# Hyena chains on their own PSUM banks, head 0's projection woven with the last filter block, output projection's first two tiles staggered

**Trace summary.** One profiled execution on the slowest core, in us unless ns is written; L12 is line 12 of the kernel. 1 busy time (PEld: TensorE's weight loads), 2 busy tenths in 40 slices (PEclk: granted clock), 3 DMA queues, 4 the chain that ended last, 5 costly groups with the idle time before them and its releaser, 6 DMA issues.

```text
span 3114.0 us, 42078 instructions; the slowest of 8 cores (3075.8 to 3114.0 us)
## 1 busy us (share of the span) xinstructions
PE 2734.2 (88%) x14666; PEld 1437.1 (46%) x14904; DVE 1400.9 (45%) x2854; ACT 982.1 (32%) x1989; POOL 297.2 (10%) x408
## 2 busy tenths in 40 slices
PE   5787699998677777599999988999999999999898
PEld 2444344444344444345555443555555555544343
DVE  4556646566556565522222255555555555400102
ACT  3444445555222212111111133444444444300101
POOL 2223200000112222100000000000000000000000
PEclk9877799999888888799999999999999999999999
DMA  9773256564633334043333642333333333576977
GB/s 191 148 142 101 74 101 105 94 124 82 130 75 65 65 77 97 14 82 61 62 61 75 147 147 98 55 68 55 68 55 68 55 68 55 114 128 114 198 143 211
DMA packets 58638, 301.50 MB, mean 97 GB/s; under 512 B 5995, under 2 KB 17803, under 8 KB 27836
## 3 DMA queue, kind: packets, MB, share of 16 engines
q0 software_dynamic: 31536, 208.88, 38.7%
q1 hardware_dynamic: 26892, 89.91, 8.8%
HBM read 470.88 MB, written 36.75 MB: 163 GB/s over the span
## 4 chain that ended last, share of the span: by engine, by line
PE 73%; DVE 12%; DMA 5%; issue 5%; ACT 4%; POOL 1%; DVEq 0%; ACTq 0%; SPq 0%; POOLq 0%
PE pb L1642 24%; PE pb L1722 10%; PE pb L1523 9%; PE pb L1050 8%; PE pb L1324 5%; PE pb L1531 4%; PE pb L819 2%; PE pb L1416 2%; PE pb L1569 2%; DMA xg0x<-xmd 2%; DVE ocv0x L1285 2%; PE pb L880 1%; PE pb L1450 1%; PE pb L757 1%; DMA kscr<-Kst 1%
## 5 line engine op out<-in xcount | busy, mean ns | idle before, releaser
L1642 PE MATMUL pb<-h,ring 128*128 128x512 bf16 (+1 forms) x4141 | 762.2, 344 | 19.0 <-DVE h L805 8.9
L1642 PEld LDWEIGHTS pb<-h,ring 128*128 128x128 bf16 x4224 | 414.8, 98 | 365.4 <-issue 17.4
L1050 PE MATMUL pb<-ring,hT 128*128 128x512 bf16 x1241 | 289.6, 386 | 16.7 <-ACT Gn L1071 12.8
L1523 PE MATMUL pb<-hT,ring 128*128 128x512 bf16 (+1 forms) x1504 | 282.3, 344 | 1.7
L1324 PE MATMUL pb<-hT,ring 128*128 128x512 bf16 (+1 forms) x1128 | 241.8, 371 | 10.4 <-DVE modT L768 5.7
L1722 PE MATMUL pb<-ring,actB 128*128 128x512 bf16 x979 | 223.5, 382 | 5.9 <-DMA ring<-wdn 4.8
L1523 PEld LDWEIGHTS pb<-hT,ring 128*128 128x128 bf16 x1536 | 150.6, 98 | 128.2 <-issue 2.5
L1050 PEld LDWEIGHTS pb<-ring,hT 128*128 128x128 bf16 x1280 | 123.7, 99 | 154.3 <-issue 26.1
L1324 PEld LDWEIGHTS pb<-hT,ring 128*128 128x128 bf16 x1152 | 119.5, 105 | 118.0 <-issue 46.5
L1569 PE MATMUL pb<-ring,merged 128*128 128x512 bf16 x625 | 143.4, 388 | 19.7 <-DVE h L798 11.7
L1651 ACT ACTIVATE uraw<-pb 128x512 f32<-128x512 f32 (+1 forms) x264 | 137.5, 521 | 70.8 <-DVE ob L1285 32.8
(11 more groups left out here) (407 smaller groups left out, 3669.3 us busy)
## 6 DMA issues: line engine op xcount, KB each, us to landing
ring<-wada POOLq DMA_DIRECT2D x48, 1024.0 KB, 14.0
ring<-wup POOLq DMA_DIRECT2D x44, 1024.0 KB, 8.0
ring<-wdn POOLq DMA_DIRECT2D x40, 1024.0 KB, 9.8
ring<-wqkvg POOLq DMA_DIRECT2D x16, 1024.0 KB, 16.9
ring<-wmg POOLq DMA_DIRECT2D x16, 1024.0 KB, 8.2
kscr<-Kst SPq DMA_DIRECT2D x8, 1280.0 KB
ring<-whyA POOLq DMA_DIRECT2D x8, 1024.0 KB, 11.2
ring<-wmb POOLq DMA_DIRECT2D x16, 512.0 KB, 8.9
```

What stands on the lines that cost most here:

```text
L1050: S.op("pe", lambda e: e.matmul(pbank[bank][:, :], hT[:, kc, ti * 128:(ti + 1) * 128], wv[:, kc % 8, :], start=(kc == 0), stop=(kc == 15)) ...
L1523: S.op("pe", lambda e: e.matmul(pbank[b0 + i_][:, 0:n_], wg[:, kc, i_ * 128:(i_ + 1) * 128], hT[:, kc, c0:c0 + n_], start=(kc == 0), stop= ...
L1642: S.op("pe", lambda e: e.matmul(ps, wv[:, kc, p * 128:(p + 1) * 128], h2[:, kc, c0:c0 + n_], start=(kc == 0), stop=(kc == 15)), r=wb + [h2 ...
```

**Starting point.**

| | us |
|---|---|
| time, median of 3 runs | 3112.95 |
| time of the profiled execution | 3115.03 |
| span of its slowest core (core 2) | 3114.0 |
| PE busy | 2734.2 (88%) |
| DVE busy | 1400.9 (45%) |
| ACT busy | 982.1 (32%) |
| POOL busy | 297.2 (10%) |

**Task.**

```python
def token_mixer(h, ...):
    proj = h @ w_in
    hy = dwconv3(proj[..., :o_ret], hy_short_w)
    x1, x2, v_h = jnp.split(hy, 3, axis=-1)
    kf = hyena_filter_fft(L, ...)            # MLP, envelope, normalised, rfft
    z = x1 * fftconv(v_h, kf[:, 0], hb[0])
    y_hy = x2 * fftconv(z, kf[:, 1], hb[1])
    q, k, v, g = jnp.split(proj[..., o_ret:o_gate], 4, axis=-1)
    ...
    o_f, r_f = ret_chunk_scan(q, k, v, gamma[0], s0[:, 0])
    o_b, r_b = ret_chunk_scan(q[:, ::-1], k[:, ::-1], v[:, ::-1], gamma[1], s0[:, 1])
    ...
    merged = g_hy * (y_hy @ w_br_hy) + g_ret * (y_ret @ w_br_ret)
    return merged @ w_out, (r_f, r_b)

def block(x, ...):
    h = rmsnorm(x, g_pre_m) * (1.0 + scale_m) + shift_m
    m, st = token_mixer(h, ...)
    x = x + gate_m * rmsnorm(m, g_post_m)
    h = rmsnorm(x, g_pre_f) * (1.0 + scale_f) + shift_f
    a, b = jnp.split(dwconv3(h @ ffn_w_up, ffn_conv), 2, axis=-1)
    f = (gelu(a) * b) @ ffn_w_down
    return x + gate_f * rmsnorm(f, g_post_f), st
```

**Patch.**

- In f1 the norm matmul nrm of a tile is issued two steps behind its tile instead of one, with three habs buffers instead of two.
- The retention tables are made beside filter blocks 5 and 6 instead of beside the last; the last filter block f2(7) is woven with head 0's projection ret_A(0), which stood alone before. SBUF tiles move for it.
- The Hyena chain of the first order has banks 6, 7 and 2, that of the second order 4, 5 and 3, and the small part's transposes come one turn later.
- Beside the last Hyena chain, the first four gate matmul groups of the merge are issued (ahead).
- In the output projection, tiles 0 and 1 do three of their four column blocks each before the fourth of either.
- modulate gives every third column chunk to POOL, also in the second use, instead of every other one in the first use.

```diff
-            S.op("pool" if which == 0 and g < 2 and kc % 2 else "dve", lambda e: e.tensor_scalar(dst[:, kc, c0:c0 + n_], dst[:, kc, c0:c0 + n_], vec[:, which, v, kc:kc + 1],
+            S.op("pool" if kc % 3 == 2 and (which == 1 or g < 2) else "dve", lambda e: e.tensor_scalar(dst[:, kc, c0:c0 + n_], dst[:, kc, c0:c0 + n_], vec[:, which, v, kc:kc + 1],
                                                   modT[:, sh0 + kc, v:v + 1], ALU.mult, ALU.add),
...
-            ha = habs[tt % 2]
+            ha = habs[tt % 3]
...
-            if tt >= 1:
-                nrm(tt - 1)
+            if tt >= 2:
+                nrm(tt - 2)
             yield
+        nrm(NT - 2)
         nrm(NT - 1)
...
-            b0 = (3, 1)[gt % 2]
+            b0 = (3, 5 if cb == 7 else 1)[gt % 2]
...
-    def tables():
-        for h in range(8):
+    def tables(heads):
+        for h in heads:
...
-    for cb in range(8):
-        if cb == 7:
-            mem.free(*xin, *xn)
-            q2 = Bump(mem, (R2, R2 + 20480))
-            msum = q2([128, 8, 128], F32, "msum", nb=8)
-            xi_bc = q2([128, 16, 128], F32, "xi", nb=8)
-            ropeC = q2([128, 8, 64], F32, "ropeC")
-            ropeS = q2([128, 8, 128], F32, "ropeS")
-            rct = mem.at(R2 + 20480, [128, 6, 128], F32, "rct")
-            et_ = mem.at(R2 + 23552, [128, 2, 128], F32, "et", nb=2)
+    for cb in range(7):
+        if cb == 4:
             S.dma("sp", rct[:], din["retc"], w=rct.b)
             S.dma("sp", ropeC[:], din["ropeC"], w=ropeC.b)
+        if cb == 6:
+            mem.free(xn[0])
+            ropeS = mem.at(R2 + 14336, [128, 8, 128], F32, "ropeS")
             S.dma("sp", ropeS[:], din["ropeS"], w=ropeS.b)
         m_, t_, g_ = plan_[cb]
-        jobs = [(f2(cb), 11), (side(m_, t_, g_), 4 * len(m_) + 4 * len(t_) + 4 * len(g_))]
-        if cb < 7:
-            jobs.append((f1(cb + 1), 11))
-        else:
-            jobs.append((tables(), 8))
+        jobs = [(f2(cb), 11), (side(m_, t_, g_), 4 * len(m_) + 4 * len(t_) + 4 * len(g_)), (f1(cb + 1), 11)]
+        if cb > 4:
+            jobs.append((tables(range(4 * cb - 20, 4 * cb - 16)), 4))
         weave(*jobs)
-    nrows = q2([32, 128], F32, "nrows")
-    S.dma("sp", nrows[:], nscr.rearrange("c (q p) -> (c q) p", p=128), r=NSCR, w=nrows.b)
-
-
-    mem.free(rct, et_)
-    p2.free()
-    p5.free()
-    pS.free()
-    p3.free()
-    w_open("R")
-
-    yretT = mem.at(R2 + 20480, [128, 8, T], BF16, "yret", nb=8)
-
+
+
+    PS = R4 + 4 * 8192
+    mem.free(*xin, h2T, xn[1], et_, rct, *Et, *hts, *w3s, *adec, *habs, s_bf[0], d_bf[0])
...
+    weave((f2(7), 11), (side((), (), (2,)), 4), (ret_A(0), 10))
+    p2.free()
+    p5.free()
+    pS.free()
+    p3.free()
+    w_open("R")
...
-    weave((ret_A(0), 11))
     S.op("pe", lambda e: e.matmul(pbank[6][:, 0:32], nrows[:], ident_f[0:32, 0:32], start=True, stop=True), r=nrows.b + [CB], w=PB(6))
     S.op("dve", lambda e: e.reciprocal(rn[:].rearrange("p a b -> p (a b)"), pbank[6][:, 0:32]), r=PB(6), w=rn.b)
     S.op("dve", lambda e: e.tensor_scalar(rnn[:], rn[:], -1.0, None, ALU.mult), r=rn.b, w=rnn.b)
     for h in range(7):
-        weave((ret_A(h + 1), 11), (ret_B(h), 13))
+        weave((ret_A(h + 1), 10), (ret_B(h), 13))
 
...
+        b0, b1, b2 = (4, 5, 3) if o_ else (6, 7, 2)
...
-                S.op("pe", lambda e: e.transpose(pbf(2)[:, (i * 2 + hf) * 128:(i * 2 + hf + 1) * 128], ab[:, hf, i * 128:(i + 1) * 128], ident_b[:]),
-                     r=[ab.b[hf], CB], w=PB(2), sig=(i == 3 and hf == 1))
-        S.op("act", lambda e: e.activation(abT[:, 0:4, :, :].rearrange("p a b c -> p (a b c)"), pbf(2)[:, :], AF.Copy), r=PB(2), w=[abT.b[0]])
-        for hf in range(2):
-            S.op("pe", lambda e: e.transpose(pbf(3)[:, hf * 128:(hf + 1) * 128], ab[:, hf, 512:640], ident_b[:]),
-                 r=[ab.b[2 + hf], CB], w=PB(3), sig=(hf == 1))
-        S.op("act", lambda e: e.activation(abT[:, 4, :, :].rearrange("p b c -> p (b c)"), pbf(3)[:, 0:256], AF.Copy), r=PB(3), w=[abT.b[1]])
+                S.op("pe", lambda e: e.transpose(pbf(b0)[:, (i * 2 + hf) * 128:(i * 2 + hf + 1) * 128], ab[:, hf, i * 128:(i + 1) * 128], ident_b[:]),
+                     r=[ab.b[hf], CB], w=PB(b0), sig=(i == 3 and hf == 1))
+        S.op("act", lambda e: e.activation(abT[:, 0:4, :, :].rearrange("p a b c -> p (a b c)"), pbf(b0)[:, :], AF.Copy), r=PB(b0), w=[abT.b[0]])
         yield
         for gp in range(3):
+            if gp == 0:
+                for hf in range(2):
+                    S.op("pe", lambda e: e.transpose(pbf(b2)[:, hf * 128:(hf + 1) * 128], ab[:, hf, 512:640], ident_b[:]),
+                         r=[ab.b[2 + hf], CB], w=PB(b2), sig=(hf == 1))
+                S.op("act", lambda e: e.activation(abT[:, 4, :, :].rearrange("p b c -> p (b c)"), pbf(b2)[:, 0:256], AF.Copy), r=PB(b2), w=[abT.b[1]])
             if gp < 2:
                 gts = (2 * gp, 2 * gp + 1)
                 for si in range(2):
-                    bk = 4 + si
+                    bk = (b0, b1)[si]
                     for gl, gt in enumerate(gts):
                         for it in range(4):
                             S.op("pe", lambda e: e.matmul(pbank[bk][:, gl * 256:(gl + 1) * 256], mG[si][:, it, gt * 128:(gt + 1) * 128],
                                                           abT[:, it, :, :].rearrange("p b c -> p (b c)"), start=(it == 0), stop=(it == 3)),
                                  r=mG[si].b + [abT.b[0]], w=PB(bk), sig=(it == 3))
-                X, Y, xb, yb, ng = pbank[4][:, :], pbank[5][:, :], PB(4), PB(5), 2
+                X, Y, xb, yb, ng = pbank[b0][:, :], pbank[b1][:, :], PB(b0), PB(b1), 2
...
-            bk = 6 + eo
+            bk = (b0, b1)[eo]
...
+        S.op("act", lambda e: e.activation(Es[:, 0:512], pbank[b0][:, :], AF.Copy, scale=rG), r=PB(b0) + rn.b, w=[Es.b[0]])
+        S.op("dve", lambda e: e.scalar_tensor_tensor(Wt[:, 0:1024:2], pbank[b1][:, :], rG, Es[:, 0:512], ALU.mult, ALU.add),
+             r=PB(b1) + rn.b + [Es.b[0]], w=[Wt.b[0]])
+        S.op("dve", lambda e: e.scalar_tensor_tensor(Wt[:, 1023::-2], pbank[b1][:, :], rnG, Es[:, 0:512], ALU.mult, ALU.add),
+             r=PB(b1) + rnn.b + [Es.b[0]], w=[Wt.b[0]])
...
+    def mg_gate(wg, wb, i_, g, bank):
+        c0, n_ = CG[g]
+        for kc in range(16):
+            S.op("pe", lambda e: e.matmul(pbank[bank][:, 0:n_], wg[:, kc, i_ * 128:(i_ + 1) * 128], hT[:, kc, c0:c0 + n_],
+                                          start=(kc == 0), stop=(kc == 15)), r=wb + [hT.b[g]], w=PB(bank), sig=(kc == 15))
+
+    def w_gate():
+        wt, wb, wi = w_take("wmg", 0)
+        return wt[:].rearrange("p (k n) -> p k n", n=256), wb, wi
+
+    def ahead():
+
+        for g in range(2):
+            for i_ in range(2):
+                mg_gate(wg0[0], wg0[1], i_, g, 6 * g + i_)
+                yield
+
+    wg0 = None
     for s in range(9):
         chains = ([hy_B(s - 1, 1)] if s else []) + ([hy_B(s, 0)] if s < 8 else [])
         jobs = [(turns(*chains), 6 * len(chains))]
         if s < 7:
             jobs.append((hy_A(s + 1), 11))
+        if s == 8:
+            wg0 = w_gate()
+            jobs.append((ahead(), 4))
         weave(*jobs)
...
-        wt, wb, wi = w_take("wmg", n)
-        wg = wt[:].rearrange("p (k n) -> p k n", n=256)
+        if n == 0:
+            wg, wb, wi = wg0
+        else:
+            wt, wb, wi = w_take("wmg", n)
+            wg = wt[:].rearrange("p (k n) -> p k n", n=256)
         wt2, wb2, wi2 = w_take("wmb", n)
...
+            gb, bb = (6, 4) if par else (0, 2)
...
+                if n > 0 or g == 2:
+                    mg_gate(wg, wb, i_, g, gb + i_)
+                S.op("act", lambda e: e.activation(sgi[:, 0:n_], pbank[gb + i_][:, 0:n_], AF.Sigmoid), r=PB(gb + i_), w=sgi.b)
...
-    for ti in range(NT):
+
+    for ti in range(2):
+        for cc in (2, 3, 0):
+            o_mm(ti, cc, ti * 4 + cc)
+    for ti in range(2):
+        o_mm(ti, 1, ti * 4 + 1)
+        o_res(ti, ti * 4)
+    x_next(0)
+    for ti in range(2, NT):
         b0 = (ti % 2) * 4
         if ti == 8:
             S.dma("sp", gm[:], vrows[1:2, :].partition_broadcast(128), r=[VSCR], w=gm.b)
         for i, cc in enumerate((2, 3, 0, 1)):
             o_mm(ti, cc, b0 + cc)
-            if ti >= 2 and i < 2:
-                x_tp(ti - 2, i, b0 + i)
-            if i == 1 and ti >= 1:
+            if i in (1, 2) if ti == 2 else i in (0, 1):
+                x_tp(ti - 2, i - (ti == 2), b0 + i - (ti == 2))
+            if i == (2 if ti == 2 else 1):
                 x_next(ti - 1)
```

More of the change, by code:

```diff
@@ L625, in build @@
     p3 = Bump(mem, (R3, R4))
+    xin = [p3([128, D], F32, f"xin{i}x") for i in range(2)]
+    h2T = p3([65, T], F32, "h2T", nb=3)
     cfG = p3([128, 8, 512], BF16, "cfG")
     sfG = p3([128, 8, 512], BF16, "sfG")
-    h2T = p3([65, T], F32, "h2T", nb=3)
+    rct = p3([128, 6, 128], F32, "rct")
     pM = Bump(mem, (R4 + 4 * 8192, R4 + 8 * 8192))
@@ L638, in build @@
```

(91 more changed lines are left out.)

**Outcome.** The kernel now needs 2.3% less time.

The changed kernel takes 0.9772 of the time before (95% interval 0.9743 to 0.98): 3038.68 and 3040.86 us against 3109.34 to 3112.95 us, some 71 us less. The median of its four runs, 3081.74 us, is higher only because in two of them one die ran at a lower clock, and these are left out of the comparison.

What follows compares the result with a forecast made beforehand. TensorE was taken to bound nearly the whole kernel, waiting in its own instruction order in three stages; 20 + 20 + 50 + 10 = 100 us, lowered to 85 us less, gave 3028 us, range 2970 to 3085.

Steps and rivals of the forecast that it cites:

- The Hyena chains: Hyena stage: of 99.6 us of TensorE waits (gated small part 40.8, banks VectorE reads 33.9 and 24.9), half, 50 us, goes.
- The later norm matmul in the filter stage: Filter stage: issuing it one step later removes 43.3 us of waits for ScalarE; half counted, 20 us, as VectorE-freed bank follows.
- The weave of the last filter block with head 0's projection: Between 300 and 400 us: the projection fills the block's gaps of about 43 us; 20 us counted.
- The gate matmuls ahead: Last stretch, 1200 to 1300 us, TensorE busy 66.8 of 100: gate matmuls moved there save about 10 us.
- Output projection and modulation: Output projection's 7.4 us weights wait goes, but second tile's evictions precede third tile's work and modulation moves to GpSimd: net nothing.
- the first two stages: Filter stage (later norm matmul) and last filter block woven with head 0's projection: 20 us gain each.
- The sum of 100 us: Whole kernel: gains of 20 + 20 + 50 + 10 us, before the forecast was lowered to 85 us less.
- the 15 us taken off it at the end: Whole kernel: 100 us lowered to 85 us, as first and third stage gains may turn into other VectorE waits.
- the first and third stage: Filter stage (20 us) and Hyena chains (50 us), whose gains may turn into other VectorE waits.

**Why the prediction was right, and which of its terms were not.**

The main cause of the result is the Hyena stage: with only its two edits (own PSUM banks for each chain, the small part's transposes a turn later) put into the kernel before, the stage fell from 570.9 to 496.0 us on core 2 and the kernel to 0.979 of its time (95% interval 0.968 to 0.9905; with all the edits 0.977). The forecast was 3028 us with a range of 2970 to 3085 us; the runs gave 3039 and 3041 us. Direction and size came out right, and the stage that was to bring most did, but the sum's terms were off in both directions: that it ended so near is in part luck.

- **The Hyena chains, forecast 50 us, were 75.** Of 99.6 us of waits, for the gated small part and for banks that VectorE still reads, half was taken, on the ground that VectorE's one queue and the shared temporaries would keep the rest. The waits named did nearly all go (9.2 us are left), and a third group went with them, that of the inverse matmul of the small part behind VectorE's convolution (20.8 us before). What came in their place is a wait of 39.1 us for modT (values of the adaptive norm) and one of 19.2 us for the gated large part. So the idle time fell by 157.6 - 104.1 = 53.5 us on core 2 with the two edits alone, near the 50 us of the forecast, though by larger terms than it had on both sides. The term that it lacked is the clock: for the same matmuls TensorE's busy time fell from 413.3 to 391.9 us, by 21.4 us, at a granted clock of 0.90 of full speed instead of 0.85. With the banks put back alone the stage grew by 28 us, with the transposes put back alone by 48 us (means of the eight cores): the order of the transposes was worth more than the banks.
- **The new wait for modT is VectorE's queue.** A projection matmul takes a bank over that VectorE must still read for modT. The operation is 0.16 us, but VectorE runs it after all that was queued before it. In the kernel after, VectorE on core 2 (start, length, engine, line):

```profile
947.23 1.54 DVE L1287 SCALAR_TENSOR_TENSOR x1c<-raw,cpack,ocv1x 128x1270 bf16<-128x1270 f32 x1
...
949.11 0.42 DVE L1433 TENSOR_TENSOR Tt0x<-pb,Ksp1x 128x256 f32<-128x256 f32 x1
...
951.16 0.42 DVE L1438 TENSOR_TENSOR QY0x<-Tt2x,Tt1x 128x256 bf16<-128x256 f32 x1
951.50 0.16 DVE L774 TENSOR_TENSOR modT<-pb,cpack 128x8 f32<-128x8 f32 x1
```

  and TensorE on the same core:

```profile
938.00 1.02 PE L772 MATMUL pb<-cpack,mrowL 128*128 128x2 f32 x8 [0.53 <-ACT mrowL L768]
...
951.81 6.24 PE L1326 MATMUL pb<-hT,ring 128*128 128x512 bf16 x16 [5.87 <-DVE modT L774]
```

  modT's input is ready at 939.0 us (938.00 + 1.02) and it runs at 951.5 us, behind a convolution and products of both chains. The Trainium skill, "PSUM — Partial Sum Buffer", section "Engine vs sequencer instructions", says that VectorE's queue is strictly first in, first out; the trace agrees: 24 other VectorE instructions start within these 12.5 us. Before, modT mostly ran 5 us after its input, with 12 instructions ahead of it, and the row was 5.7 us; with the banks put back alone it was 5.0 us. So this wait came with the chains' own banks, which let TensorE come to this point earlier in VectorE's queue.
- **The later norm matmul in the filter stage, forecast 20 us, was about 3, if anything.** It was to take away 43.3 us of waits and give half back. The waits for ScalarE's absolute values fell to 28.4 us on core 2, but TensorE met the filter matmul's bank instead (24.0 to 31.7 us). Undoing this step alone moved the stage's end by 3.3 us as the mean of the cores, less than the 4.8 us by which kernels with the same filter stage differ. And the stage ended 6.1 us later than before on core 2 (8.4 us as the mean of the cores): blocks 5 and 6, beside which the retention tables now stand, take longer, a cost that no term of the forecast had. That is read from when the last matmul group of each block starts. Before, the first row below ends with block 3 (228.0 us), the second begins with block 4 and ends with block 6 (270.5, 341.7 us), and the third begins with block 5 (303.9 us):

```profile
L880 PE MATMUL pb<-s_bf1x,cfP x4: 271/272/273, 145.5 to 228.0; 128*128 128x256 bf16 x4
...
L880 PE MATMUL pb<-s_bf0x,cfP x4: 272/347/421, 270.5 to 341.7; 128*128 128x256 bf16 x4
...
L880 PE MATMUL pb<-s_bf1x,cfP x4: 269/344/417, 303.9 to 373.3; 128*128 128x256 bf16 x4
```

  After, in the same order:

```profile
L887 PE MATMUL pb<-s_bf1x,cfP x4: 269/271/273, 145.3 to 222.7; 128*128 128x256 bf16 x4
...
L887 PE MATMUL pb<-s_bf0x,cfP x4: 272/321/390, 265.8 to 347.2; 128*128 128x256 bf16 x4
...
L887 PE MATMUL pb<-s_bf1x,cfP x4: 273/345/417, 304.3 to 409.3; 128*128 128x256 bf16 x4
```

  Block 3 is 5.3 us earlier and block 4 still 4.7 us, block 5 is 0.4 us and block 6 5.5 us later. From block 4 to block 6 all six kernels with the tables there take 81 to 82 us as the mean of the cores, also the one with the norm matmul put back; the two without take 70 us. That the tables (and not the regrouped modulation beside them) took these 10 us is likely, but was not tried alone.
- **The weave of the last filter block with head 0's projection, forecast 20 us, gained 21 and gave it back.** The forecast read gaps of 43 us between 300 and 400 us; 11.6 us of them lie ahead of this stretch (339.2 to 428.3 us), in which TensorE was idle for 31.7 us. On core 2 the projection of head 0 ended 89.1 us after the last filter matmul before (at 428.3 us) and 67.8 us after (at 413.1 us); the block was also rid of the tables, so not all of it need be the weave. Then TensorE waited 10.0 us for the load of the filter norms, which the alone-standing projection had covered before; with the matmul on them moved behind head 1, the stage was 12.3 us shorter on core 2 and 9.4 us as the mean of the cores. The other 10 us went in heads 1 to 7 (322.9 us before, 333.0 us after on core 2, from head 1's first projection matmul to the Hyena projection's first), at a clock of 0.92 in the first of them and 0.96 in most of the rest, against 0.96 to 1.00 before. Waits for yr (a head's normalised output, 18.6 us) and QKT (its transposed queries and keys, 4.9 us) became waits for SmA (its masked scores, 14.4 us) and QKT (11.6 us). That is little more idle time. On core 1, where both traces have all the matmuls, heads 1 to 7 before and then after:

```profile
426.00:749.10 323.10, 299.50 (x1905) 151.35 (x1905) 198.17 (x621) 185.67 (x507) 15.35 (x29) 0.98 0.56 106
427.30:759.80 332.50, 306.43 (x1905) 153.89 (x1904) 194.37 (x619) 185.00 (x499) 14.43 (x28) 0.96 0.52 103
```

  Idle time grew by 2.5 us (23.6 to 26.1 us), busy time for the same 1905 matmuls by 6.9 us, at a clock of 0.96 instead of 0.98. Whether the projection's 10 steps in place of 11 are the cause of the new waits was not tried.
- **The gate matmuls ahead, forecast 10 us, were 12.5**: from the last inverse to the end of the merge 423.8 us before, 411.3 us after, and 423.6 us where only the Hyena chains were changed. Of the 64 matmuls that were moved, 48 (12.4 us) run within the Hyena stage, which is no longer for them: 496.2 us, against 496.0 us without them.
- **Output projection and modulation, forecast nothing, cost 8 us.** The output projection took 174.8 us instead of 169.4 us on core 2 (174.7 instead of 167.2 us as the mean of the cores). The order of the first two tiles costs 4.3 us of it (put back alone, 174.7 to 170.4 us). FFN up is 2.5 us longer; its first matmuls wait for the modulated last group, 10.3 us instead of 8.9 us. GpSimd now does five of sixteen parts of it in turn with VectorE, at 772 against 412 ns for 128x512 (medians). The Trainium skill, "Trainium Architecture — The Big Picture", section "The five engines, in one table", calls GpSimd two times slower than VectorE at streaming elementwise work; the trace has 1.9 times (772 / 412). What the modulation alone costs was not tried.

On core 2 the forecast had 40 us of gain in the first two stages, where 5 us were lost (6.1 - 1.2); 60 us in Hyena and the gates, where 87 us were gained (74.7 + 12.5); and nothing at the output, where 8 us were lost (5.4 + 2.5). The sum of 100 us became 74, and the 15 us taken off it at the end brought the forecast near by luck: they were taken off the first and third stage together, and the third gave more than its term. All the edits other than the two in the Hyena stage together gained nothing that can be told: what the gates and the retention stage brought (12.5 + 1.2 us), the filter stage, the output projection and FFN up took back (6.1 + 5.4 + 2.5 us).

**What to carry to other kernels.**

Where several chains are woven into one engine's order, look at each wait as a place in that order: moving two small transposes of each chain by one turn was worth 48 us here, and separate PSUM banks for the two chains 28 us (each taken back alone), without one operation less. A wait that is taken away moves the engine to the next one, so price it by the stage's length and not by its row: 17 us less of norm waits shortened the filter stage by some 3 us, no more than its scatter, and 83 us of bank waits were worth 33 us on the same core. Where the net idle time does fall, look at the busy time too: with 53.5 us less idle time the same matmuls took 21.4 us less. And a small transfer that was covered by a stage standing alone (the norms, 10 us) comes to light when that stage is woven away.

**What had not been expected of the hardware.**

After a short wait TensorE's granted clock can fall for the work behind it. In the kernel after, TensorE waited 2.06 us for SmA (a retention head's masked scores) at 582.7 us; the windows of core 2 ahead of the wait and behind it:

```profile
578.70:582.10 3.40, 3.40 (x19) 1.55 (x17) 3.02 (x9) 2.02 (x7) 0.00 (x0) 1.00 1.04 178
585.10:590.20 5.10, 5.10 (x20) 2.05 (x18) 2.69 (x9) 1.07 (x3) 0.00 (x0) 0.67 0.98 187
```

Sixteen 512-column matmuls take 3.62 us in the first and 5.29 us in the second, at a mean clock of 1.00 and 0.67 of full speed: in the second the granted clock is at its lower level (1.2 GHz) up to 588.4 us and at its upper level (2.4 GHz) from 588.6 us on. Six of the seven waits of this kind in heads 1 to 7 on this core have the lower level behind them; the one that ends at 491.5 us has not. Over the Hyena stage, with its two edits alone, the clock went from 0.85 to 0.90 with TensorE idle for 104 instead of 158 us, and the same matmuls took 391.9 instead of 413.3 us, so the removed waits paid 21.4 us on top of themselves.
